# Half of a depthwise convolution's channels computed on GpSimd beside VectorE

**Profiler page.** One profiled execution on the slowest core, in us unless ns is written; L12 is line 12 of the kernel. 1 busy time (PEld: TensorE's weight loads), 2 busy tenths in 40 slices (PEclk: granted clock), 3 DMA queues, 4 the chain that ended last, 5 costly groups with the idle time before them and its releaser, 6 DMA issues.

```text
span 2331.7 us, 40004 instructions
## 1 busy us (share of the span) xinstructions
PE 2067.8 (89%) x15496; PEld 1958.7 (84%) x15496; DVE 1464.4 (63%) x2070; ACT 1161.9 (50%) x1812; POOL 149.2 (6%) x167
## 2 busy tenths in 40 slices
PE   6999877879999999878879998888699988996998
PEld 6999867879999999867879997855699987566998
DVE  5665698656655656698656655653597466435963
ACT  5445644444445444744444445445565444555743
POOL 0071000000000001000000001000200000002000
PEclk9999989989999999989989998968899989578999
DMA  5555323345555545333344553501254535012643
GB/s 205 182 168 180 127 100 109 122 161 178 173 171 185 191 156 170 128 112 107 128 170 170 172 180 132 188 22 36 82 208 152 190 110 177 1 54 91 215 137 116
DMA packets 53823, 329.83 MB, mean 141 GB/s; under 512 B 5968, under 2 KB 6736, under 8 KB 28496
## 3 DMA queue, kind: packets, MB, share of 16 engines
q1 hardware_dynamic: 53712, 328.34, 40.7%
HBM read 327.27 MB, written 1.05 MB: 141 GB/s over the span
## 4 chain that ended last, share of the span: by engine, by line
PE 57%; DVE 16%; ACT 11%; DVEq 5%; issue 5%; DMA 4%; POOLq 1%; POOL 1%; ACTq 0%; SPq 0%
PE bank L592 16%; PE bank L594 16%; PE bank L593 16%; DVE w_lo L571 7%; ACT w_hi L565 5%; DMA raw<-in_w 4%; DVE conv L1213 2%; DVEq L1207 2%; DVEq L902 1%; PE bank L1496 1%; PE bank L604 1%; PE bank L606 1%; PE bank L1487 1%; PE bank L613 1%; PE bank L1483 1%
## 5 line engine op out<-in xcount | busy, mean ns | idle before, releaser
L571 DVE TENSOR_TENSOR w_lo<-raw,w_hi 128x2048 fp32r<-128x2048 f32 (+2 forms) x360 | 719.8, 2000 | 437.4 <-ACT w_hi L565 435.2
L592 PE MATMUL bank<-h_hi,w_hi 128*128 128x256 f32 x2704 | 780.9, 289 | 24.1 <-DVE w_lo L571 22.9
L593 PE MATMUL bank<-h_lo,w_hi 128*128 128x256 f32 x2704 | 772.6, 286 | 0.0
L594 PE MATMUL bank<-h_hi,w_lo 128*128 128x256 f32 x2704 | 772.3, 286 | 0.0
L565 ACT ACTIVATE w_hi<-raw 128x2048 fp32r<-128x2048 f32 (+2 forms) x360 | 601.4, 1672 | 223.8 <-DMA raw<-in_w 168.0
L592 PEld LDWEIGHTS bank<-h_hi,w_hi 128*128 128x128 f32 x2704 | 527.7, 195 | 27.7 <-DVE w_lo L571 17.7
L593 PEld LDWEIGHTS bank<-h_lo,w_hi 128*128 128x128 f32 x2704 | 527.4, 195 | 1.1
L594 PEld LDWEIGHTS bank<-h_hi,w_lo 128*128 128x128 f32 x2704 | 526.7, 195 | 0.0
L592 PE MATMUL bank<-hid_hi,w_hi 128*128 128x256 f32 x1056 | 297.5, 282 | 6.5 <-DVE conv L1804 6.5
L593 PE MATMUL bank<-hid_lo,w_hi 128*128 128x256 f32 x1056 | 297.2, 281 | 0.0
L594 PE MATMUL bank<-hid_hi,w_lo 128*128 128x256 f32 x1056 | 297.1, 281 | 0.0
(11 more groups left out here) (347 smaller groups left out, 3272.6 us busy)
## 6 DMA issues: line engine op xcount, KB each, us to landing
raw<-in_w SPq DMA_DIRECT2D x196, 1024.0 KB, 4.8
raw<-in_w SPq DMA_DIRECT2D x96, 704.0 KB, 4.0
raw<-in_w SPq DMA_DIRECT2D x52, 768.0 KB, 4.1
raw<-in_w SPq DMA_DIRECT2D x12, 512.0 KB, 3.5
raw<-in_w SPq DMA_DIRECT2D x4, 576.0 KB, 3.7
x<-in_x SPq DMA_DIRECT2D x1, 1024.0 KB, 4.9
out<-x SPq DMA_DIRECT2D x4, 256.0 KB, 2.4
const<-in_const SPq DMA_DIRECT2D x1, 548.0 KB, 5.5
```

The lines of the kernel that those rows point to most:

```text
L571: dve.tensor_tensor(w_lo[:, s % SPLIT_SLOTS, 0:n], raw[:, s % RAW_SLOTS, 0:n], w_hi[:, s % SPLIT_SLOTS, 0:n].bitcast(F32), ALU.subtract).t ...
L592: pe.matmul(out, hi, x_hi, start=start, stop=False)
L593: pe.matmul(out, hi, x_lo, start=False, stop=False)
L594: return pe.matmul(out, lo, x_hi, start=False, stop=stop)
```

**Timings so far.**

| what | value |
|---|---|
| profiled execution, its own time | 2333.56 us |
| its span | 2331.7 us |
| PE busy | 2067.8 us, 89% |
| DVE busy | 1464.4 us, 63% |
| ACT busy | 1161.9 us, 50% |
| POOL busy | 149.2 us, 6%, 167 instructions |
| chain that ended last | PE 57%, DVE 16%, ACT 11%, DVEq 5%, issue 5%, DMA 4%, POOLq 1%, POOL 1% |
| L1213, the taps on DVE, x240 | 107.0 us, mean 481 ns |
| 313 to 335 us, busy | PE 14.82, DVE 20.24, ACT 10.46, POOL 0.00 of 22.00 us |
| 335 to 390 us, busy | PE 43.64, DVE 49.48, ACT 29.73, POOL 0.00 of 55.00 us |
| 390 to 422 us, busy | PE 25.07, DVE 27.37, ACT 8.89, POOL 0.00 of 32.00 us |

**Task.**

```python
def causal_depthwise_conv(x, w, b):
    k = w.shape[0]                       # 31 taps
    y = lax.conv_general_dilated(
        x, w[:, None, :].astype(x.dtype), window_strides=(1,), padding=[(k - 1, 0)],
        dimension_numbers=('NWC', 'WIO', 'NWC'), feature_group_count=x.shape[-1])
    return y + b.astype(x.dtype)

def conformer_conv_branch(pc, dw_w, dw_b, ln_g, ln_b, w_pw, b_pw):
    c = pc[..., :CONV_CH] * jax.nn.sigmoid(pc[..., CONV_CH:])      # CONV_CH = 512
    c = causal_depthwise_conv(c, dw_w, dw_b)
    c = jax.nn.silu(layer_norm(c, ln_g, ln_b))
    return c @ w_pw + b_pw

def hybrid_mixer(h, ...):
    proj = h @ w_in + b_in               # pa, pb, pc, pg
    ...                                  # y_a from a recurrence, y_b from attention, y_c from the function above
    gates = jax.nn.sigmoid(pg).reshape(*pg.shape[:-1], N_BRANCH, D_MODEL)
    merged = gates[..., 0, :] * y_a + gates[..., 1, :] * y_b + gates[..., 2, :] * y_c
    return merged @ w_out

for l in range(DEPTH):                   # DEPTH = 2
    x = x + 0.5 * swiglu(...)
    x = x + hybrid_mixer(...)
    x = x + 0.5 * swiglu(...)
```

**Change tried.** VectorE computes tiles 0 and 1 of `conv`, 62 instructions a layer where it had 124, and `TAPS_AT` gives fewer of them to the steps `pc` and `A`. GpSimd computes tiles 2 and 3 once the last `pc` tile has been evacuated: its first tap is one tensor_scalar a tile, each of the 30 others one tensor_scalar (the product with the tap's weight, into `acc` or `std`) and one tensor_tensor (the addition into `conv`) a tile, with a drain between the products and the additions and another ahead of the next tap. `stat_mu` waits for both engines.

```diff
-        conv_ready = signal("conv_ready", 1)
+        conv_ready = signal("conv_ready", 2)
...
-                        pe.wait_ge(*conv_ready(l, 1))
+                        pe.wait_ge(*conv_ready(l, 2))
...
-        TAPS_AT = dict(pc=4, uq=1, uk=2, uv=2, S=2, A=7, B=12)
+        TAPS_AT = dict(pc=2, uq=1, uk=2, uv=2, S=2, A=3, B=12)
...
-                for pair, j in ((pair, j) for pair in range(2) for j in range(CONV_TAPS)):
+                for j in range(CONV_TAPS):
                     dve.drain()
-                    for t in range(2 * pair, 2 * pair + 2):
+                    for t in range(2):
                         w = col("dw_w", CONV_TAPS * t + j)
...
-                        if j == CONV_TAPS - 1 and t == 3:
+                        if j == CONV_TAPS - 1 and t == 1:
                             last.then_inc(conv_ready.sem, 1)
                         yield
...
+            pool.drain()
+            pool.wait_ge(*work1.taken(l, ("pc", 3)))
+            for j in range(CONV_TAPS):
+                weight = lambda t: col("dw_w", CONV_TAPS * t + j)
+                if j == 0:
+                    for t in (2, 3):
+                        pool.tensor_scalar(conv[:, t], glu[:, t, 0:T], weight(t), col("dw_b", t), ALU.mult, ALU.add)
+                    continue
+                pool.tensor_scalar(acc[:], glu[:, 2, j:j + T], weight(2), None, ALU.mult)
+                pool.tensor_scalar(std[:], glu[:, 3, j:j + T], weight(3), None, ALU.mult)
+                pool.drain()
+                pool.tensor_tensor(conv[:, 2], conv[:, 2], acc[:], ALU.add)
+                last = pool.tensor_tensor(conv[:, 3], conv[:, 3], std[:], ALU.add)
+                if j < CONV_TAPS - 1:
+                    pool.drain()
+            last.then_inc(conv_ready.sem, 1)
```

**Outcome.** Run time went up by 1.9%.

The changed kernel took 2378.64 us (median of 4 runs, 2373.41 to 2380.22) against 2331.53 us before: the ratio is 1.0187, with a 95% interval of 1.0159 to 1.0216. By the medians it is 47 us slower, by the ratio some 44 us; whether that is more than 2% the interval leaves open. The profiled execution took 2373.41 us, 39.8 us more than that of before. It is the fastest of the four runs of the changed kernel; what follows explains these 39.8 us, and the 7 us between them and the medians' 47 are spread between executions.

What follows compares the result with a forecast made beforehand. VectorE was taken to bound the kernel up to stat_mu, with GpSimd the longer arm after the change. GpSimd's 112 us plus 32 us of blocking a layer, 62 us for both layers on 2331, gave 2393 us, range 2345 to 2450.

Steps and rivals of the forecast that it cites:

- That VectorE bounded this stretch, and that its relief is real but spent waiting: From the last pc tile to stat_mu: VectorE busy some 90%; about 29 us a layer leave it, spent waiting.
- That GpSimd's own work takes 112 us: GpSimd's convolution before stat_mu: a two-tile tap 3.7 us, 30 with the first tap about 112 us, ending where VectorE ended.
- That VectorE's subtractions hold GpSimd up: Beside GpSimd's taps: about 17 w_lo subtractions, 30 us, and smaller tensor_tensors, some 12 us, block it 32 us a layer.
- That both layers add 2 x 32 us: At stat_mu in both layers: 32 us later each, 64 us, less a few for weights split ahead, 62 us on 2331.
- The other side, 2304 us: GpSimd hardly held up, products at half cost, ending near 395 us; TensorE at stat_mu near 408; 2304 us; faster chance 0.10.

**Why the prediction was right, and where it was off.**

The prediction was 2393 us, slower, in a range of 2345 to 2450; the measured 2378.64 us are slower and lie in it. It forecast a loss of 62 us, and 47 were measured by the medians, 39.8 between the profiled executions.

**The main cause.** GpSimd needs 133.7 us in the first layer for two tiles of the convolution, counted from the last evacuated `glu` tile, and 134 us in the second. TensorE would be ready for `stat_mu` after 99 us, and VectorE alone, with all four tiles, let it begin after 112 us. So TensorE stands still for 34.4 and 33.3 us in the two layers, and `stat_mu` comes 19.5 us later in the first layer and, with another 19.0, 38.5 us later in the second. That the length of GpSimd's work is the cause is shown: with 16 of its 31 taps, and the others left out, it is done after 71 us, nothing waits for it, and the kernel takes 2305.77 us, a ratio of 0.9885 to the kernel before; with one tap it takes 2294.0 us. The 133.7 us have two parts. 107.7 us are GpSimd's own instructions, which use up what VectorE's relief had won; 26 us are time in which VectorE's instructions held GpSimd up, and they make the loss. With VectorE's subtractions for the low parts of the weights (`w_lo`) cut from 1536 to 64 columns, GpSimd took 113.7 us and the kernel 2342.46 us, a ratio of 1.0021.

**That VectorE bounded this stretch, and that its relief is real but spent waiting: right.** With GpSimd's work all but left out the kernel gained 1.6%, about 37 us. The changed kernel had most of this in hand when TensorE arrived 12 us a layer sooner, relative to the last `glu` tile, than `stat_mu` used to begin, and lost it in the wait at `stat_mu`. Not all that leaves VectorE comes out at TensorE: in the stretch up to `stat_mu` the taps took 27 us less with GpSimd's one tap, and TensorE arrived 16.6 us sooner. With all of GpSimd's taps beside them, VectorE's 57 taps of the stretch took 35.4 us in place of 27.6. TensorE's own matmuls had a part in the gain: the same 611 took 86.0 us before, at a mean granted clock of 0.90 of full speed, and 80.0 us in the changed kernel, at 0.96.

**That GpSimd's own work takes 112 us: nearly right.** Products of 0.93 and additions of 0.74 us, taken from the making of the rotary tables, measured 0.92 and 0.72 us, and as instructions behind each other start 0.02 to 0.04 us before the one ahead ends, a tap of two tiles takes 3.54 us and not 3.7. That makes 107.7 us.

**That VectorE's subtractions hold GpSimd up: right, but mis-sized.** The prediction counted about 17 subtractions at their full 1.75 us, 30 us, and 12 us for smaller instructions, and took 10 off for overlap: 32 us a layer. 26 were lost. Before the change the stretch held 14 of the long subtractions; in GpSimd's longer time 16 fell, and each cost it 1.3 us, 20.7 us by the rows, because GpSimd was still busy with an instruction when the subtraction began: one issued 0.3 us into the subtraction took 2.25 us in place of 0.92. The smaller instructions cost 5.0 us and not 12. The run with the subtractions cut to 64 columns says the same: GpSimd's time fell by 20 us. The hold goes both ways: a subtraction that VectorE issued in the changed kernel 0.25 us into an addition on GpSimd took 2.29 us in place of 1.76, and GpSimd's next product then took 2.24 us.

The Trainium skill, page "SBUF — State Buffer", section "Who interferes with whom", says that a VectorE instruction with two SBUF inputs contends with a GpSimd instruction that reads SBUF, and that one with at most one SBUF input does not, outside the modes that use two ports. The runs agree on two inputs: computing the subtraction as a scalar_tensor_tensor, which reads the same two tensors, left GpSimd's time at 134.2 us and the kernel at 2381.08 us. They agree on one: beside VectorE's reductions and its instructions with the other input in PSUM (where TensorE's results lie), GpSimd's instructions kept their times within 0.03 us. VectorE's tensor_scalar, which reads one tensor, was held up all the same, 4.70 us in place of 0.40 beside a 4.56 us addition on GpSimd; this would be the page's exception, but no row shows the mode.

**That both layers add 2 x 32 us: too much.** The term left out is the start: with fewer taps between its `pc` steps VectorE evacuated the last `glu` tile at 307.04 us and not at 309.48, 2.4 us sooner. The repaired sum closes: 32 us, less 4.3 of the shorter own work, 6 of the smaller hold and 2.4 of the earlier start, is 19.3 us, and `stat_mu` came 19.5 us later in the first layer. The second layer added 19.0 us.

**The other side, 2304 us, in which GpSimd is hardly held up, its products take half the time, and TensorE arrives near 408 us: its condition was not met.** GpSimd's products took what the old rows said, and it was held up for 26 us. What it said would follow is borne out: TensorE arrived at 406.5 us, and with 16 taps, so that GpSimd was done in time, the kernel took 2305.77 us. With most of the hold taken away and the products as slow as they are, the kernel took 2342.46 us, which is no gain.

**What to carry to other kernels.**

Before work goes to a second engine, compare what it needs from its earliest start, at its own measured rate, with the moment at which the next consumer would be ready once the first engine is relieved, not only with the old moment: here 108 us of work met 99 us of room, and 112 us before the change. The first comparison says whether there is a gain, the second whether there is a loss. Then add what the two engines take from each other; in this kernel 16 long VectorE instructions with two SBUF inputs cost GpSimd 20 us in a stretch of 100, and that made the loss. The split has to follow the rates: half of the tiles was too much for GpSimd, while 16 of its 31 taps ended 29 us before anyone needed them. No run here gave GpSimd a smaller share with VectorE computing the rest, so what such a split gains is not shown.

**What the runs showed of the hardware that was not expected.**

- A multiplication by a column on GpSimd (128x256, one tensor read) takes 0.92 us, longer than the addition of two tensors, 0.72 us.
- Exchanging tensor_tensor for scalar_tensor_tensor changes neither VectorE's time for 128x1536 (1.76 us both) nor the hold on GpSimd (a 0.92 us product took 2.25 us beside either).
- A VectorE instruction that reads one tensor can be held up by GpSimd: a tensor_scalar of 128x256, 0.40 us alone, took 4.70 us when it was issued 0.02 us behind a 4.56 us addition on GpSimd. VectorE's reductions of 128x256 kept their 0.41 us beside GpSimd's taps.
- GpSimd's presence slows VectorE as well: the median tap went from 483 to 551 ns, and 15 taps on GpSimd moved TensorE's arrival at `stat_mu` by 4.4 us.
